# A decoder layer's feed-forward: the gate and the up unit of a pair multiplied chunk by chunk in turn

## The chip, the cores and the metric

The kernel runs on one core of one Trainium2 chip. The metric is the device time of one execution in microseconds; three executions of the kernel before took 565.81, 569.61 and 569.99 us, so the median is 569.61 us. TensorE (PE in the profile) multiplies, VectorE (DVE) and ScalarE (ACT) prepare its operands and read its results, SyncE (SP) issues nearly all loads, GpSimd (POOL) does little.

## The reference, cut to what matters

One step of a hybrid decoder layer for 256 prompt tokens and 8 sample tokens, 264 columns together. The layer begins and ends with a SwiGLU feed-forward, each with its own weights, and a mixer of pooling, sparse attention and cross-attention stands between:

```python
D_MODEL = 1024; D_FF = 2816

def swiglu_ffn(x, g, w_in, w_out):
    gate, up = jnp.split(rmsnorm(x, g) @ w_in, 2, axis=-1)
    return (jax.nn.silu(gate) * up) @ w_out

x = x + 0.5 * swiglu_ffn(x, ffn1_norm, ffn1_w_in, ffn1_w_out)
# mixer: h = rmsnorm(x) @ w_in; pooling, block-sparse attention, cross-attention; x = x + concat @ w_out
x = x + 0.5 * swiglu_ffn(x, ffn2_norm, ffn2_w_in, ffn2_w_out)
```

The change touches only the product with the feed-forwards' `w_in` (1024 x 5632: 22 column blocks of 128 for the gate, 22 for up).

## The kernel before, in words

Everything is fp32 input multiplied as three products of rounded parts: with x = x_hi + x_lo and w = w_hi + w_lo, a chunk takes w_hi·x_hi, w_hi·x_lo and w_lo·x_hi (`three`, lines 1471 to 1473). All three add into the same PSUM bank.

**Units.** The weights come in units of 512 KB, 128 partitions x 1024 elements. Of a feed-forward's first matmul a unit is one block of 128 output columns, with its 1024 input rows as eight chunks of 128. Units 0 to 43 are those of the first feed-forward: even ones a gate block, odd ones the up block that belongs to it. Units 94 to 137 are those of the second. Units 44 and on (138 and on) are what the program multiplies next. A pair is a gate unit and its up unit; pair p of the first feed-forward is units 2p and 2p + 1. One unit is 8 chunks x 3 = 24 matmuls, each 128x128 weights against 264 columns.

**Ring.** A unit passes through one of four slots (unit number modulo 4) of `raw`, `w_hi` and `w_lo`: SP loads `raw` (line 453) when DVE has finished with the slot's former unit (`lo_ready`); ACT rounds `raw` to `w_hi` (`split`, line 693) when the load has landed and PE has finished the slot's former unit (`w_used`); DVE takes the difference `w_lo` (line 994) and tells `lo_ready`; PE waits for `lo_ready` of the unit, and tells `w_used` with its last matmul.

**Loops.** The first six pairs of each feed-forward are written out. Pairs 6 to 21 run in hardware loops, `ffn_in_loop` on every engine, one iteration for two pairs (s = 0 and 1; banks 4, 5 and 6, 7). In the first feed-forward the loops are cut at iteration 6 for sixteen transposes. For each pair ACT does: `split` of the up unit of the next pair, `split` of the gate unit of the pair after next, then the silu (line 718). DVE does: the difference of that up unit, the gate's read from PSUM (`gate`, line 1030), the difference of that gate unit, the up's read from PSUM (line 1035, tells `gu_free`), and three more operations for the hidden rows (lines 1040, 1042, 1044). In the loop `split(n0 + 3 + 2s)` is the up unit of the next pair, and `split(n0 + 4 + 2s)` the gate unit that takes the slot which this pair's gate unit leaves. Each engine works in order. In the first feed-forward four iterations also carry two `m_lo` operations on DVE (line 1264) and two `m_hi` on ACT (line 842), for the memory tokens. SP's queue there also carries pages of the key cache and constants.

Of the kernel before, what the change touches and what calls it, by code (L numbers as in the profile page):

```python
# [15 lines left out]
P = 128  # L16
D = 1024
KT = D // P
# [4 lines left out]
N = NS + NP  # L23
# [15 lines left out]
RING = 4  # L39
# [8 lines left out]
U_IN, U_OUT = (U_FFN1, U_FFN2), (U_OUT1, U_OUT2)  # L48
LEAD = 2
GU_BANK, GU_BANK_2, ROW_BANK = 4, 0, 3  # L50
# [11 lines left out]
M_ORDER = (4, 5, 6, 7, 0, 1, 2, 3)  # L62
# [47 lines left out]
def layer(nc, a):  # L110

    ctx = ExitStack()
    with ctx:
# [17 lines left out]
        x_hi = place("x_hi", [P, KT, N], F32R)  # L131
        x_lo = place("x_lo", [P, KT, N], F32R)
# [116 lines left out]
        bank = [banks[:, i, :] for i in range(8)]  # L249
# [9 lines left out]
        hi_ready, lo_ready, w_used = sem("hi_ready"), sem("lo_ready"), sem("w_used")  # L259
# [1208 lines left out]
        def _(pe):  # L1468
            def three(out, lhs, rhs, start, stop):

                pe.matmul(out, lhs[0], rhs[0], start=start, stop=False)  # L1471
                pe.matmul(out, lhs[0], rhs[1], start=False, stop=False)  # L1472
                return pe.matmul(out, lhs[1], rhs[0], start=False, stop=stop)  # L1473

            def weights(slot, c0, c1):
                return w_hi[:, slot, c0:c1], w_lo[:, slot, c0:c1]
# [4 lines left out]
            def ffn_unit(f, i, j, k_at=None, b0=GU_BANK):  # L1481

                n = U_IN[f] + j
                pe.wait_ge(lo_ready, i * 4 + (n + 1))
                for idx, k in enumerate((range(KT), M_ORDER)[f]):
                    if k_at is not None:
                        pe.wait_ge(xlo_ready, k_at + idx + 1)
                    mm = three(bank[b0 + j][:, 0:N], weights(n % RING, k * P, (k + 1) * P),
                               (x_hi[:, k, :], x_lo[:, k, :]), idx == 0, idx == KT - 1)
                mm.then_inc(w_used, 1)  # L1490

            def ffn_unit_high_first(f, j):

                n = U_IN[f] + j
                pe.wait_ge(hi_ready, n + 1)
                for idx, k in enumerate(M_ORDER):
                    pe.matmul(bank[GU_BANK + j][:, 0:N], w_hi[:, n % RING, k * P:(k + 1) * P], x_hi[:, k, :], start=idx == 0, stop=False)  # L1497
                    pe.matmul(bank[GU_BANK + j][:, 0:N], w_hi[:, n % RING, k * P:(k + 1) * P], x_lo[:, k, :], start=False, stop=False)  # L1498
                pe.wait_ge(lo_ready, n + 1)
                for idx, k in enumerate(M_ORDER):  # L1500
                    mm = pe.matmul(bank[GU_BANK + j][:, 0:N], w_lo[:, n % RING, k * P:(k + 1) * P], x_hi[:, k, :],  # L1501
                                   start=False, stop=idx == KT - 1)
                mm.then_inc(w_used, 1)
# [12 lines left out]
            def ffn_in_loop(f, lo, hi):  # L1516
                with pe.Fori(lo, hi) as i:
                    for s in range(2):
                        pe.wait_ge(gu_free, i * 2 + (s + HT * f - 1))
                        for half in range(2):  # L1520
                            ffn_unit(f, i, 2 * s + half)

            hidden = lambda k: tuple(h[:, ds(k, 1), :].rearrange("p a n -> p (a n)") for h in (h_hi, h_lo))

# [151 lines left out]
            for half in range(2):  # L1676
                for j in range(2):
                    pe.wait_ge(lo_ready if half else first_lo, j + 1)
                    for k in range(4 * half, 4 * half + 4):
                        pe.wait_ge(xlo_ready, k + 1)  # L1680
                        mm = three(bank[GU_BANK + j][:, 0:N], weights(j, k * P, (k + 1) * P), (x_hi[:, k, :], x_lo[:, k, :]),
                                   k == 0, k == KT - 1)
# [5 lines left out]
            for t in range(3):  # L1688
                n, c0 = (NS, P, P)[t], (0, NS, NS + P)[t]
# [3 lines left out]
                mm = pe.matmul(bank[ROW_BANK][:, c0:c0 + n], ones[0:n, :], x_diag[0:n, t, 0:n], start=True, stop=True)  # L1693
# [10 lines left out]
            for j in range(4):  # L1704
                pe.wait_ge(lo_ready, U_MEM + j + 1)
                for t in range(2):
                    for kk in range(2):
                        k = 2 * j + kk
# [250 lines left out]
```

## Time and profile before

| | |
|---|---|
| median of 3 executions | 569.61 us (565.81 to 569.99) |
| profiled execution, its own time | 565.83 us |
| its span | 564.0 us |
| PE busy | 557.9 us (99%) |
| PE weight loads busy | 517.7 us (92%) |
| DVE / ACT busy | 396.1 us (70%) / 268.8 us (48%) |
| granted TensorE clock | 1.00 of full speed over the span |
| DMA | 128.40 MB, mean 228 GB/s |

The span is the profiled core's time from first to last instruction; 1.8 us of the execution's own 565.83 us lie outside. Matmuls are pipelined: the profile gives each 0.28 us, but one starts every 0.12 us, so PE's busy time covers the span without telling how well it is used, and the distance from start to start is the number to read. The times of the stages can be found by counting matmuls and weight splits.

### The profile page before, as it was taken

The page shows a single profiled execution, that of the slowest core. Times are in us where ns is not written, and L with a number is a line of the kernel's source. Part 1 is how long each engine was busy: PE and PEld are TensorE (multiplying, and loading weights), DVE is VectorE, ACT ScalarE, POOL GpSimd, SP SyncE. Part 2 cuts the span into 40 slices and gives each one's busy share as a digit, 9 for nine tenths or more (in the row PEclk, how much of TensorE's full clock was granted, in tenths as well). Part 3 has the DMA queues.
Part 4 walks back from the last instruction along what each step waited for, and adds up shares of the span by engine and source line. Part 5 has one row for each costly group of instructions (what it writes and reads, how often), then busy time and mean ns, then how long its engine had stood idle before and what let it go on. Part 6 is the DMA issues. An engine that isn't in the chain of part 4 may idle for free.

```text
span 564.0 us, 13419 instructions
## 1 busy us (share of the span) xinstructions
PE 557.9 (99%) x5103; PEld 517.7 (92%) x5103; DVE 396.1 (70%) x708; ACT 268.8 (48%) x421; POOL 17.7 (3%) x24
## 2 busy tenths in 40 slices
PE   9999999999999999999999999999999999999997
PEld 7999999999899998666776779999999999999996
DVE  4776878885588877799925584687977777564343
ACT  5843455444543337343634786475444443433331
POOL 1000000000000003000000000140000000000000
PEclk9999999999999999999999999999999999999999
DMA  8799999784568564899999973655776666465512
GB/s 231 200 281 289 259 313 294 227 256 146 200 213 271 210 201 142 296 342 383 363 299 378 375 285 130 170 176 162 213 200 190 179 184 187 147 222 173 174 66 78
DMA packets 133160, 128.40 MB, mean 228 GB/s; under 512 B 6616, under 2 KB 104047, under 8 KB 133111
## 3 DMA queue, kind: packets, MB, share of 16 engines
q1 hardware_dynamic: 132543, 127.24, 71.4%
q10 hardware_dynamic: 576, 0.61, 0.3%
q8 instruction: 26, 0.43, 0.3%
q14 instruction: 15, 0.12, 0.1%
HBM read 125.12 MB, written 2.83 MB: 227 GB/s over the span
## 4 chain that ended last, share of the span: by engine, by line
PE 96%; DVE 2%; DMA 1%; ACT 0%; issue 0%; SPq 0%
PE banks L1471 28%; PE banks L1472 27%; PE banks L1473 27%; PE banks L1479 3%; PE banks L1621 3%; PE banks L1898 2%; PE banks L1593 1%; PE banks L1848 1%; PE banks L1819 1%; DMA x_rows<-in_x_prompt 1%; DVE prob_pair L1414 0%; PE banks L1497 0%; PE banks L1501 0%; PE banks L1498 0%; PE banks L1884 0%
## 5 line engine op out<-in xcount | busy, mean ns | idle before, releaser
L693 ACT ACTIVATE w_hi<-raw 128x1024 fp32r<-128x1024 f32 x158 | 165.8, 1057 | 182.8 <-PE banks L1473 148.7
L994 DVE TENSOR_TENSOR w_lo<-raw,w_hi 128x1024 fp32r<-128x1024 f32 x158 | 193.7, 1232 | 77.9 <-ACT w_hi L693 76.3
L1471 PE MATMUL banks<-x_hi,w_hi 128*128 128x264 f32 x752 | 214.4, 285 | 0.0
L1472 PE MATMUL banks<-x_lo,w_hi 128*128 128x264 f32 x752 | 213.0, 283 | 0.0
L1473 PE MATMUL banks<-x_hi,w_lo 128*128 128x264 f32 x752 | 213.0, 283 | 0.0
L1471 PEld LDWEIGHTS banks<-x_hi,w_hi 128*128 128x128 f32 x752 | 141.6, 188 | 1.0 <-issue 0.6
L1472 PEld LDWEIGHTS banks<-x_lo,w_hi 128*128 128x128 f32 x752 | 141.7, 188 | 0.0
L1473 PEld LDWEIGHTS banks<-x_hi,w_lo 128*128 128x128 f32 x752 | 141.0, 188 | 0.0
L1471 PE MATMUL banks<-h_hi,w_hi 128*128 (+1 forms) x352 | 100.2, 285 | 0.0
L1473 PE MATMUL banks<-h_hi,w_lo 128*128 (+1 forms) x352 | 100.2, 285 | 0.0
L1472 PE MATMUL banks<-h_lo,w_hi 128*128 (+1 forms) x352 | 100.0, 284 | 0.0
L1472 PEld LDWEIGHTS banks<-h_lo,w_hi 128*128 128x128 f32 x352 | 66.5, 189 | 0.0
L1471 PEld LDWEIGHTS banks<-h_hi,w_hi 128*128 128x128 f32 x352 | 66.2, 188 | 0.3 <-ACT mem_kv L855 0.3
L1473 PEld LDWEIGHTS banks<-h_hi,w_lo 128*128 128x128 f32 x352 | 66.3, 188 | 0.0
L1005 DVE STREAM_TRANSPOSE kv<-kv 128x1024 f32<-128x1024 f32 x28 | 34.0, 1230 | 0.0
L718 ACT ACTIVATE sg<-sg 128x264 f32<-128x264 f32 x44 | 18.4, 417 | 32.7 <-DVE sg L1030 32.4
L1035 DVE TENSOR_TENSOR h_tmp<-banks,rstd 128x264 f32<-128x264 f32 x44 | 18.9, 429 | 21.1 <-PE banks L1473 21.0
L1471 PE MATMUL banks<-w_hi,x_hi 128*128 128x512 f32 x64 | 28.0, 438 | 0.3 <-ACT qp L780 0.3
L1473 PE MATMUL banks<-w_hi,x_lo 128*128 128x512 f32 x64 | 25.3, 395 | 0.0
L1472 PE MATMUL banks<-w_lo,x_hi 128*128 128x512 f32 x64 | 25.2, 394 | 0.0
L1044 DVE TENSOR_TENSOR h_lo<-h_tmp,h_hi 128x264 f32 (+1 forms) x44 | 19.1, 434 | 3.6
L1040 DVE TENSOR_TENSOR h_tmp<-sg,h_tmp 128x264 f32<-128x264 f32 x44 | 19.1, 433 | 2.2 <-ACT sg L718 0.9
(290 smaller groups left out, 510.0 us busy)
## 6 DMA issues: line engine op xcount, KB each, us to landing
raw<-in_ffn_w_in SPq DMA_DIRECT2D x86, 512.0 KB, 4.8
raw<-in_ffn_w_out SPq DMA_DIRECT2D x44, 512.0 KB, 4.3
kv<-in_cache_k SPq DMA_DIRECT2D x56, 256.0 KB, 5.1
kv<-in_cache_v SPq DMA_DIRECT2D x48, 256.0 KB, 6.2
raw<-in_w_in SPq DMA_DIRECT2D x12, 512.0 KB, 5.9
late_slot<-in_cache_v SPq DMA_DIRECT2D x16, 256.0 KB, 5.5
raw<-in_w_out SPq DMA_DIRECT2D x8, 512.0 KB, 7.6
raw<-in_mem_w_kv SPq DMA_DIRECT2D x4, 512.0 KB, 3.5
```

The lines of the kernel that those rows point to most:

```text
L693: act.activation(w_hi[:, n % RING, :], raw[:, n % RING, :], ACT.Copy).then_inc(hi_ready, 1)
L718: act.activation(sg[:, s, :], sg[:, s, :], ACT.Silu).then_inc(silu_ready, 1)
L994: vec.tensor_tensor(w_lo[:, n % RING, :], raw[:, n % RING, :], w_hi[:, n % RING, :].bitcast(F32), ALU.subtract).then_inc(lo_ready, 1)
L1005: vec.transpose(key_pair(g), key_pair(g)).then_inc(k_turned8, 1)
L1035: vec.tensor_tensor(h_tmp[:, s, :], bank[b0 + 2 * s + 1][:, 0:N], rstd[:], ALU.mult).then_inc(gu_free, 1)
L1040: vec.tensor_tensor(h_tmp[:, s, :], sg[:, s, :], h_tmp[:, s, :], ALU.mult).then_inc(hm_ready, 1)
L1044: vec.tensor_tensor(h_lo[:, ds(c, 1), :].rearrange("p a n -> p (a n)"), h_tmp[:, s, :], h_hi[:, ds(c, 1), :].rearrange("p a n -> p (a n)") ...
L1471: pe.matmul(out, lhs[0], rhs[0], start=start, stop=False)
L1472: pe.matmul(out, lhs[0], rhs[1], start=False, stop=False)
L1473: return pe.matmul(out, lhs[1], rhs[0], start=False, stop=stop)
L1479: return pe.transpose(out, in_, ident[0:k, 0:k])
L1621: mm = pe.matmul(bank[LG_BANK][32 * hp:32 * hp + 32, half * NP:(half + 1) * NP], q_cols[:, c0:c0 + 32], keys[:, 4 * hp + c], start=(b4 == ...
```

## The change

PE's loops no longer multiply the gate unit whole and then the up unit whole. For each of the eight chunks PE does the three matmuls of the gate unit into one bank, then the three of the up unit into the other. It therefore waits once, before the pair, until both units are ready, and both units tell `w_used` at the end of the pair, the gate unit three matmuls ahead of the up unit. The pairs 0 to 5 that are written out are as before; 16 pairs of each feed-forward change. No other engine's code is touched.

```diff
+            def ffn_both(f, i, s):
+
+                n = U_IN[f] + 2 * s
+                pe.wait_ge(lo_ready, i * 4 + (n + 2))
+                for idx, k in enumerate((range(KT), M_ORDER)[f]):
+                    for half in range(2):
+                        mm = three(bank[GU_BANK + 2 * s + half][:, 0:N], weights((n + half) % RING, k * P, (k + 1) * P),
+                                   (x_hi[:, k, :], x_lo[:, k, :]), idx == 0, idx == KT - 1)
+                        if idx == KT - 1:
+                            mm.then_inc(w_used, 1)
+
...
                 with pe.Fori(lo, hi) as i:
                     for s in range(2):
                         pe.wait_ge(gu_free, i * 2 + (s + HT * f - 1))
-                        for half in range(2):
-                            ffn_unit(f, i, 2 * s + half)
+                        ffn_both(f, i, s)
```

On PE, in the loop's body, this stood at the middle of a pair before (x_hi, x_lo the activations, w_hi, w_lo the weights; 264 columns; the rows before it are seven more trios of the gate unit):

```order
L1471 MATMUL banks<-x_hi,w_hi 128x264
L1472 MATMUL banks<-x_lo,w_hi 128x264
L1473 MATMUL banks<-x_hi,w_lo 128x264
L1484 REGISTER_ALU
L1471 MATMUL banks<-x_hi,w_hi 128x264 [waits lo_ready]
L1472 MATMUL banks<-x_lo,w_hi 128x264
L1473 MATMUL banks<-x_hi,w_lo 128x264
```

The gate unit ended there and the up unit began with its own wait for `lo_ready`. Now the pair begins as follows, and runs from there through sixteen trios with no wait between them:

```order
L1528 UNCONDITIONAL_BRANCH
L1528 ISA
L1495 ISA [waits gu_free]
L1471 MATMUL banks<-x_hi,w_hi 128x264 [waits lo_ready]
L1472 MATMUL banks<-x_lo,w_hi 128x264
L1473 MATMUL banks<-x_hi,w_lo 128x264
L1471 MATMUL banks<-x_hi,w_hi 128x264
L1472 MATMUL banks<-x_lo,w_hi 128x264
L1473 MATMUL banks<-x_hi,w_lo 128x264
```

The wait in the pair's middle is gone; the second trio here is the up unit's first chunk, and the one wait ahead of it asks for both units. The number of matmuls is the same.

## Rows read from the trace of the kernel before

**Rows 1.** The page: span, engine shares, and the chain that ended last.

```profile
span 564.0 us, 13419 instructions
PE 557.9 (99%) x5103; PEld 517.7 (92%) x5103; DVE 396.1 (70%) x708; ACT 268.8 (48%) x421; POOL 17.7 (3%) x24
...
PE 96%; DVE 2%; DMA 1%; ACT 0%; issue 0%; SPq 0%
```

**Rows 2.** Windows, columns as its first line; mixer output, second feed-forward's loop, its output.

```profile
core 0: us, PE busy (x) PEld busy (x) DVE busy (x) ACT busy (x) POOL busy (x), PEclk, DMA share, GB/s
...
348.00:362.00 14.00, 14.00 (x118) 14.00 (x117) 7.36 (x9) 7.26 (x9) 0.00 (x0) 1.00 0.72 209
420.00:480.00 60.00, 60.00 (x499) 60.00 (x498) 44.99 (x73) 25.17 (x31) 0.00 (x0) 1.00 0.62 180
500.00:550.00 50.00, 50.00 (x412) 50.00 (x412) 20.84 (x17) 17.56 (x17) 0.00 (x0) 1.00 0.47 160
```

**Rows 3.** Timeline of PE where a gate unit ends: start, duration, operation.

```profile
432.47 0.28 PE L1473 MATMUL banks<-x_hi,w_lo 128*128 128x264 f32 x1
432.59 0.28 PE L1471 MATMUL banks<-x_hi,w_hi 128*128 128x264 f32 x1
```

**Rows 4.** Timeline of ACT over the same pair; in brackets idle time before.

```profile
432.79 1.06 ACT L693 ACTIVATE w_hi<-raw 128x1024 fp32r<-128x1024 f32 x1 [1.84 <-PE banks L1473]
433.75 0.41 ACT L718 ACTIVATE sg<-sg 128x264 f32<-128x264 f32 x1
435.69 1.06 ACT L693 ACTIVATE w_hi<-raw 128x1024 fp32r<-128x1024 f32 x1 [1.52 <-PE banks L1473]
```

**Rows 5.** Timeline of DVE over the same pair.

```profile
432.84 0.43 DVE L1030 TENSOR_TENSOR sg<-banks,rstd 128x264 f32<-128x264 f32 x1
433.88 1.23 DVE L994 TENSOR_TENSOR w_lo<-raw,w_hi 128x1024 fp32r<-128x1024 f32 x1 [0.61 <-ACT w_hi L693]
435.69 0.43 DVE L1035 TENSOR_TENSOR h_tmp<-banks,rstd 128x264 f32<-128x264 f32 x1 [0.58 <-PE banks L1473]
...
437.57 1.23 DVE L994 TENSOR_TENSOR w_lo<-raw,w_hi 128x1024 fp32r<-128x1024 f32 x1
```

**Rows 6.** Timeline of DVE in an iteration with m_lo, first feed-forward.

```profile
95.42 0.43 DVE L1035 TENSOR_TENSOR h_tmp<-banks,rstd 128x264 f32<-128x264 f32 x1 [0.52 <-PE banks L1473]
...
97.04 0.87 DVE L1264 SCALAR_TENSOR_TENSOR m_lo<-banks,gains,m_hi 128x256 fp32r<-128x256 f32 x2
97.83 1.22 DVE L994 TENSOR_TENSOR w_lo<-raw,w_hi 128x1024 fp32r<-128x1024 f32 x1
```

**Rows 7.** Windows of line 1471 alone (first two), then of line 994 alone.

```profile
0.00:58.40 58.40, 36.79 (x128) 24.11 (x128) 1.00 0.91 253
...
365.25:400.66 35.41, 22.89 (x80) 15.10 (x81) 1.00 0.57 166
...
0.00:60.90 60.90, 19.37 (x16) 1.00 0.90 250
...
354.00:401.45 47.45, 19.74 (x15) 1.00 0.60 172
```

**Rows 8.** Timeline of PE at two places where a pair begins.

```profile
58.31 0.28 PE L1473 MATMUL banks<-x_hi,w_lo 128*128 128x264 f32 x1
58.57 0.39 PE L1471 MATMUL banks<-x_hi,w_hi 128*128 128x264 f32 x1
...
400.69 0.28 PE L1471 MATMUL banks<-x_hi,w_hi 128*128 128x264 f32 x1
```

**Rows 9.** Timeline of ACT and DVE ahead of these two places.

```profile
55.64 1.06 ACT L693 ACTIVATE w_hi<-raw 128x1024 fp32r<-128x1024 f32 x1 [6.01 <-DMA raw<-in_ffn_w_in]
57.37 1.06 ACT L693 ACTIVATE w_hi<-raw 128x1024 fp32r<-128x1024 f32 x1 [0.36 <-DMA raw<-in_ffn_w_in]
...
59.69 1.22 DVE L994 TENSOR_TENSOR w_lo<-raw,w_hi 128x1024 fp32r<-128x1024 f32 x1
...
400.25 1.22 DVE L994 TENSOR_TENSOR w_lo<-raw,w_hi 128x1024 fp32r<-128x1024 f32 x1
```

**Rows 10.** Waits from 17 to 85 us (total, times, longest); the page's loads.

```profile
ACT w_hi L693 <- DMA raw<-in_ffn_w_in: 18.8, 11, 6.0
...
raw<-in_ffn_w_in SPq DMA_DIRECT2D x86, 512.0 KB, 4.8
```

## The prediction

> **What bounds the kernel now.** I read the page first: its chain of work is PE for 96% and PE is busy for 99% [rows 1], so the reader should look for what makes PE's stream longer or shorter. Busy time can't tell that, because matmuls overlap; the windows can. In the loop of the second feed-forward 499 matmuls start or run in 60.00 us [rows 2]; two or three of these only hang over from before the window's start, so one starts every 60.00/497 = 0.121 us. Where a gate unit ends, the next unit's first matmul starts 0.12 us after the last one [rows 3]: there is no bubble between units. A pair is 48 matmuls, 48 x 0.1208 = 5.80 us, and PE does nothing but these. The other engines have slack: in that pair ACT sat idle 1.84 and 1.52 us until PE let go of a slot, DVE 0.61 and 0.58 us [rows 4, 5]. So a PE stall of any size goes straight into the end time, and there is hardly a bubble that the change could remove. The interesting question is how far ahead of PE the weights are, for the change moves two events: PE asks for the up unit 24 matmuls earlier, and lets go of the gate unit's slot 21 matmuls later.
>
> **Part 1, the matmuls: 0.** The count is unchanged, 16 pairs x 2 x 48 = 1536 of them in another order. The only new thing is that the bank changes after every third. The mixer's output and the feed-forward's output already change bank after every third (the loop over m in `outer`). Their rows give 14.00/116 = 0.1207 us for the first and 50.00/410 = 0.1220 us for the second [rows 2]. So the turn of the bank costs between 0 and 0.0012 us a matmul, 0 to +1.8 us in all. I take 0: the first of these two has fixed addresses, as the changed loop has, and the second reads its activations at an address out of a register. One register operation less in each pair (the middle wait) is hidden, as no bubble stands there [rows 3].
>
> **Part 2, the pair's wait in steady state: 0, but with little left.** Call T the moment at which ACT and DVE see the up unit's end. The last matmul started 0.32 us before the release was acted on (432.47 against 432.79) [rows 3, 4], so the next pair begins at T - 0.20, and the one after that at T + 5.60. By then both slots of the finished pair must hold new weights. The gate unit now ends three matmuls before, at T - 0.36. From there: ACT splits the new gate unit at T - 0.36; DVE starts its difference 1.09 us later as it did (432.79 to 433.88), at T + 0.73, and ends at T + 1.96 [rows 4, 5]. The gate's read and the silu (0.43 and 0.41 us) lie beside it: read from T - 0.31 to T + 0.12, silu to about T + 1.05, and then ACT splits the up unit, done near T + 2.1. DVE goes on with the up's read at T + 1.96; from there to the difference of the new up unit it took 437.57 - 435.69 = 1.88 us, so that starts at T + 3.84 and ends at T + 5.07 [rows 5]. PE wants it at T + 5.60. It holds by 0.5 us. Before, the gate's release started the first half of this chain 2.9 us earlier, and the up unit was wanted 2.9 us later. In four iterations of the first feed-forward the stretch from up's read to difference is 97.83 - 95.42 = 2.41 us, 0.53 us longer, for the two m_lo [rows 6]; there the margin is 0.0 us. I take 0 and keep up to 0.3 us for each of the four as a bound, +1.2 us.
>
> Behind the waiting PE stand the loads. SP issues the next load into a slot when its difference is done, so the up slot's is issued at about T + 5.2, that is T' - 6.4 for the pair two further on, whose release is 11.60 us later; it lands 4.8 us later in the median [rows 10], at T' - 1.6, and ACT wants it at T' + 1.05. Margin 2.6 us in the second feed-forward, less in the first, where key pages share the queues. PE's other wait, `gu_free`, asks for the pair before last: read by T + 2.4, wanted at T + 5.60.
>
> **Part 3, the two places where the weights are late: +3.2 us.** A stall lasts once: PE starts later by the amount, and everything after it shifts. What counts is the latest pair of each stage.
>
> First feed-forward: by count of line 1471, 128 = 16 units have begun before 58.40 us, so the matmul at 58.57 is unit 16's first, pair 8 [rows 7, 8]. By count of line 994, which begins with unit 2 (the first two are split in halves on another line), the difference that starts at 59.69 is the 16th, unit 17's [rows 7, 9]. It ends at 60.91. Today PE needs it only after unit 16, at 61.47. With the change pair 8 waits for it: start near 60.96 instead of 58.57, **+2.39 us**. It is that late because unit 16's load was: ACT waited 6.01 us for it [rows 9], and unit 17 comes behind. Pair 6 would wait as well, under a microsecond, but that lies inside the 2.39. For pair 9, two units later, PE arrives at 60.96 + 5.80 = 66.76, and by the chain of part 2 the units of pair 10 are there 0.5 us ahead.
>
> Second feed-forward: from 365.25 us on, 80 = 10 firsts, units 94 and 97 to 105 (95 and 96 go by other lines), so 400.69 is unit 106's start [rows 7, 8]. The 15th difference since unit 93's ends before 401.47 (400.25 + 1.22): unit 107's [rows 7, 9]. So pair 6 starts near 401.52 instead of 400.69, **+0.83 us**. The differences behind it are early again.
>
> Between the stages nothing gives it back: PE's row in the chain is 96% and it waits nowhere for long [rows 1].
>
> **Sum.** 0 + 0 + 2.39 + 0.83 = +3.2 us. Against the profiled execution's 565.83 us (span 564.0 and 1.8 outside) this is 569.0 us. That execution is at the low end of the three shown; their median is 3.8 us above. Against the median the sum gives 569.61 + 3.2 = **572.8 us**, +0.56%.
>
> **What the Trainium skill says.** "TensorE: Matmul & The Clock Gate", under "Wait — 56ns, not 53.3ns?", gives the warm distance as columns/2.4 + 2.5 ns, by which an estimate for 264 columns is 112.5 ns; the trace shows 121 ns [rows 2], so it disagrees here, and by that rule 1536 matmuls would have 12.7 us to gain if banks were the reason. "Perfetto Trace Analysis", under "Matmuls", wants groups to rotate through banks so that one's evacuation overlaps the next group; this speaks mildly against the change, which reads gate and up after one shared end. By that rule the sum would stay, as two more banks are in work meanwhile and the trace agrees that the reads are short (0.43 us each) [rows 5].
>
> **Rivals.**
> - *The same bank is what holds a matmul back.* At the full clock, 2.4 GHz, 264 columns are 110 ns; 10.8 ns of each 120.8 are unexplained. If adding into one bank again and again were their cause, a bank change at each third matmul would remove a third: 1536/3 x 10.8 = 5.5 us, and at best all, 16.6 us. That gives 567.3 down to 556.2 us. Against it: the two stages that already turn banks run at 120.7 and 122.0 ns [rows 2]. 4%, taken at its lower end, 558 us. The skill's page above names the smaller floor that this rival leans on.
> - *The lateness is absorbed.* If in most executions the latest unit of the first feed-forward is a gate unit, or the stall is met by one that stood there anyway, the 2.39 us shrink towards 0. ACT's 18.8 us of waits for loads [rows 10] show that lateness there depends on loads, and the spread of 4 us between executions may be the same. Then 569.61 + 0.8 = 570.4 us. 15%.
> - *The ring has lost its lead (slower).* Now four slots hold just two pairs and nothing is ahead. The place is the up unit's chain of part 2; from a margin of 0.5 us on, every delay repeats in each of 16 or 32 pairs. A load that lands 1.1 us later than the ring allows (7.5 us from issue instead of 4.8 already leaves nothing), or a chain 0.6 us longer than my rows say, costs 0.3 us in 32 pairs: +9.6 us, 582.4 us; in the first feed-forward alone half, 577.6 us. For it: the key pages in the queue until iteration 6, and the margin of 0.0 with m_lo. Against it: by my rows the chain closes, and its links are all measured. 14%.
> - *The change does nothing.* Not possible in PE's order; but if the loops' waits were all met early, it would read as the second rival without its 0.8 us. 3%, 569.6 us.
>
> **Chances and range.** My forecast 60%, absorbed 15%, lead lost 14%, banks 4%, nothing 3%, and 4% for what I don't see. One per cent, 5.7 us, is about what a measurement of this kernel tells from no change. The forecast lies within it, but executions differ by 4 us, so I put 8 of its 60 points above +1%. Faster by over 1%: 4% (banks). Within 1%: 52 + 15 + 3 + 4 = 74%. Slower by over 1%: 8 + 14 = 22%. The range takes in the forecast read against the low executions (569.0), the absorbed case with it (567.5), the bounds of parts 1 and 2 above (572.8 + 1.8 + 1.2 = 575.8) and half of the lead-lost cases: 567.5 to 577.6 us.
>
> **What would show it.** The first matmul of pair 8 should start near 61.0 us right after a difference, with a PE gap of 2.4 us before it, and one of 0.8 us before pair 6 of the second feed-forward. Within the loops matmuls should still start every 0.121 us with no gap between pairs; DVE should show the chain gate, difference, up, difference packed, with about 0.5 us idle per pair, and ACT's splits both right after a pair's end. Gaps of equal size at each pair would mean the lead is lost; a distance near 0.117 or below, that the bank matters; no gap near 61 us, that the lateness was absorbed.

## The result, and the profile after

| | before | changed |
|---|---|---|
| median of 12 executions | 566.56 us | 571.94 us |
| lowest and highest | 565.62 to 569.99 | 570.20 to 574.56 |
| ratio, 95% interval | | 1.0083 (1.0060 to 1.0106) |
| profiled execution, its own time | 565.83 us | 574.49 us |
| its span | 564.0 us | 572.7 us |

The change makes the kernel slower by 0.83%, some 4.7 us (3.4 to 6.0). The forecast was +0.56% and 572.8 us, in a range of 567.5 to 577.6 us; the median over more executions of before turned out 3 us lower than that of the three known ahead, and the two medians above lie 5.4 us apart. The profiled execution of the change is one of its slow ones, and that of before one of its fast ones, so their spans differ by 8.7 us and not all of that belongs to the change.

The page of the changed kernel, to be read against [rows 1]:

```profile
span 572.7 us, 13387 instructions
PE 565.1 (99%) x5103; PEld 523.6 (91%) x5103; DVE 396.0 (69%) x708; ACT 264.8 (46%) x421; POOL 17.7 (3%) x24
...
PE 82%; DVE 8%; DMA 3%; issue 3%; ACT 2%; SPq 0%; DVEq 0%; ACTq 0%
...
L1471 PE MATMUL banks<-x_hi,w_hi 128*128 128x264 f32 x752 | 215.7, 287 | 1.2 <-DVE w_lo L994 1.2
```

PE has the same 5103 matmuls and is busy for 99% as before: its busy time only grew with the span. Two things are new. DVE, ACT and the loads hold 13% of the chain that ended last, where they held 3%: the chain now runs through late weights. And PE now waited for `w_lo` for 1.2 us, where no such wait stood before.

**Where the 8.65 us are.** The release of each unit dates its end, so the two traces can be laid side by side:

| stretch, by units | before | changed | more |
|---|---|---|---|
| start to the end of unit 11 | 46.71 | 51.11 | +4.40 |
| 12 to 43, first loops | 94.79 | 96.76 | +1.97 |
| 44 to 105, output, mixer, unlooped pairs | 259.07 | 259.10 | +0.03 |
| 106 to 137, second loop | 92.80 | 95.04 | +2.24 |
| 138 to 159, output | 64.43 | 64.44 | +0.01 |

(Numbers are starts of last matmuls, in us.) The changed code is in the second and fourth row only: +4.2 us there. (The profile of before has a delay of its own in the second row: in [rows 8] pair 8 starts 0.26 us after the last matmul and its second matmul 0.23 us later, 0.25 us in all over the usual distances, and e4's and e11's profiles, whose first loops are those of before, take 94.55 us there.) The 4.40 us at the start come ahead of any changed instruction.

**The longer pair.** The second loop in the same window, before and then changed (columns: window, its length, then busy time and count of PE, PEld, DVE, ACT, POOL, PE's granted clock, DMA share, GB/s):

```profile
425.00:485.00 60.00, 60.00 (x499) 60.00 (x498) 45.05 (x73) 24.51 (x31) 0.00 (x0) 1.00 0.62 183
```

```profile
425.00:485.00 60.00, 60.00 (x492) 60.00 (x492) 43.75 (x71) 23.91 (x31) 0.00 (x0) 1.00 0.60 176
```

Seven matmuls fewer are in the window of 60 us, at the same granted clock and with no gap. Over ten pairs in the middle of either loop, a pair lasts 5.800 us before and 5.880 us changed, 122.5 ns from matmul to matmul instead of 120.8. 32 pairs x 0.080 = 2.56 us: over half of what the change costs, and in the forecast it stood at 0.

**The late weights.** PE at pair 6 of the first feed-forward, which the forecast named and gave no cost of its own, and then at the two pairs where it put its stalls, pair 8 of the first feed-forward and pair 6 of the second, against [rows 8]:

```profile
51.11 0.28 PE L1473 MATMUL banks<-x_hi,w_lo 128*128 128x264 f32 x1
51.48 0.39 PE L1471 MATMUL banks<-x_hi,w_hi 128*128 128x264 f32 x1
...
63.22 0.28 PE L1473 MATMUL banks<-x_hi,w_lo 128*128 128x264 f32 x1
63.91 0.39 PE L1471 MATMUL banks<-x_hi,w_hi 128*128 128x264 f32 x1 [0.41 <-DVE w_lo L994]
64.14 0.29 PE L1472 MATMUL banks<-x_lo,w_hi 128*128 128x264 f32 x1
...
406.97 0.28 PE L1473 MATMUL banks<-x_hi,w_lo 128*128 128x264 f32 x1
407.99 0.39 PE L1471 MATMUL banks<-x_hi,w_hi 128*128 128x264 f32 x1 [0.74 <-DVE w_lo L994]
408.22 0.28 PE L1472 MATMUL banks<-x_lo,w_hi 128*128 128x264 f32 x1
```

and DVE just ahead of them, against [rows 9]:

```profile
62.64 1.22 DVE L994 TENSOR_TENSOR w_lo<-raw,w_hi 128x1024 fp32r<-128x1024 f32 x1
...
406.72 1.22 DVE L994 TENSOR_TENSOR w_lo<-raw,w_hi 128x1024 fp32r<-128x1024 f32 x1
```

The difference of the up unit ends at 407.94 and PE's first matmul starts at 407.99, 0.05 us behind; from 407.09, where it would have come without the wait, that is 0.90 us. The second matmul then comes 0.23 us later instead of 0.12, as after every stall: 1.0 us in all, 0.83 forecast. At 63.91 it is 0.57 + 0.11 us, and at 51.48 another 0.25 + 0.11 us: together 1.04 us, or 0.8 more than the 0.25 us that the profile of before lost at pair 8, where 2.39 was forecast. PE was 4.9 us later here than in the profile of before (63.22 against 58.31 us), 4.4 of it from the start, while the loads, which nobody had held up, were some 3 us later (the unit's difference ended at 63.86 instead of 60.91).

**The chain in steady state** held. ACT and DVE in one pair of the second loop, against [rows 4, 5]:

```profile
443.16 1.06 ACT L693 ACTIVATE w_hi<-raw 128x1024 fp32r<-128x1024 f32 x1 [3.56 <-PE banks L1473]
444.12 0.41 ACT L718 ACTIVATE sg<-sg 128x264 f32<-128x264 f32 x1
444.44 1.05 ACT L693 ACTIVATE w_hi<-raw 128x1024 fp32r<-128x1024 f32 x1
```

```profile
443.16 0.43 DVE L1030 TENSOR_TENSOR sg<-banks,rstd 128x264 f32<-128x264 f32 x1 [0.62 <-PE banks L1473]
444.25 1.23 DVE L994 TENSOR_TENSOR w_lo<-raw,w_hi 128x1024 fp32r<-128x1024 f32 x1 [0.66 <-ACT w_hi L693]
445.40 0.42 DVE L1035 TENSOR_TENSOR h_tmp<-banks,rstd 128x264 f32<-128x264 f32 x1
...
447.27 1.23 DVE L994 TENSOR_TENSOR w_lo<-raw,w_hi 128x1024 fp32r<-128x1024 f32 x1
```

ACT's two waits of 1.84 and 1.52 us have become one of 3.56 us, and both splits follow the pair's end. With T = 443.52 the last difference ends at 448.50, T + 4.98; forecast T + 5.07. PE asks for it at T + 5.68 and passes without a gap. In the iterations with m_lo the pair's second matmul came 0.02 to 0.04 us late, three times, so the margin of 0.0 us was read rightly too. The longer pair helped by 0.08 us, which the forecast had not counted: in the profile of e12 (below), with the same waits and releases and a pair of 5.80 us, these three pairs last 0.10 to 0.13 us longer than their neighbours, and in that of e6, which lets the gate's slot go two matmuls later still, 0.20 to 0.27.

**The start.** The first rows of PE, before and changed:

```profile
5.76 2.13 PE L1479 MATMUL banks<-ident,x_rows 8*128 8x8 f32 x12 [0.26 <-DMA x_rows<-in_x_prompt]
7.73 0.83 PE L1668 MATMUL banks<-ones 128*128 128x128 f32 x6
8.50 2.16 PE L1479 MATMUL banks<-ident,x_rows 8*128 8x8 f32 x12
```

```profile
6.15 3.32 PE L1479 MATMUL banks<-ident,x_rows 8*128 8x8 f32 x12 [0.51 <-DMA x_rows<-in_x_prompt]
9.26 1.49 PE L1678 MATMUL banks<-ones 128*128 128x128 f32 x6
10.68 3.35 PE L1479 MATMUL banks<-ident,x_rows 8*128 8x8 f32 x12
...
16.69 0.42 PE L1472 MATMUL banks<-x_lo,w_hi 128*128 128x264 f32 x1
16.91 0.42 PE L1473 MATMUL banks<-x_hi,w_lo 128*128 128x264 f32 x1
```

The same transposes take 3.32 us instead of 2.13, and matmuls of 264 columns start every 220 ns until 17.4 us, which is 264 columns at 1.2 GHz; in the trace of before the first ones start every 120 ns. The granted clock reads 1.00 in both windows, and yet the trace knows better: its record of that clock begins, at full speed, only at 5.2 us in the profile of before and at 17.4 us in that of the change, and from there on the distances are halved. Ahead of a record the column shows 1.00 all the same, so the 1.00 "over the span" in the table of the profile before does not hold for its first 5.2 us either: until then matmuls on ones start every 213 ns, and later ones every 111 ns. Before the first transpose PE stood waiting for the inputs, with a distance of 0.93 us from the last matmul on ones instead of 0.55.

This is a matter of the execution and not of the change. Of the fourteen profiles here four, of before and of changed kernels alike in their first 12 units, have the late record (17.0 to 17.4 us; the change, e3, e5 and e10), and end unit 11 at 50.9 to 51.1 us; those with an early one and ten matmuls on ones end it at 46.7 to 47.1. The twelve times of before fall into heaps, seven at 565.6 to 567.1 and four at 569.6 to 570.0 us, and those of the change likewise, six at 570.2 to 571.3 and two at 574.5 to 574.6. Heap against heap the change costs 4.9 us (from middle to middle of the lower ones) and 4.6 us. Not all of the spread is the start: the other four of the change, 572.6 to 574.2 us, have a mean granted clock of 0.990 to 0.994 on record, and one of before lies apart at 568.53. No such execution was profiled, so where they lost their time is open.

### The profile page after: what moved, and what is told of

The parts are those of the page before. It is cut to its first block, busy times and chain, and to the rows that moved or that the text cites. A ratio compares the mean times of both kernels' runs of the same rounds, so it can differ in the third digit from the quotient of the medians.

```text
span 572.7 us, 13387 instructions
## 1 busy us (share of the span) xinstructions
PE 565.1 (99%) x5103; PEld 523.6 (91%) x5103; DVE 396.0 (69%) x708; ACT 264.8 (46%) x421; POOL 17.7 (3%) x24
## 4 chain that ended last, share of the span: by engine, by line
PE 82%; DVE 8%; DMA 3%; issue 3%; ACT 2%; SPq 0%; DVEq 0%; ACTq 0%
PE banks L1471 24%; PE banks L1472 23%; PE banks L1473 23%; PE banks L1479 4%; PE banks L1631 3%; DVE w_lo L994 2%; DMA raw<-in_ffn_w_in 2%; PE banks L1908 2%; PE banks L1603 1%; ACT w_hi L693 1%; PE banks L1858 1%; PE banks L1829 1%; DVE h_tmp L1040 1%; DMA x_rows<-in_x_prompt 1%; DVE sg L1030 1%
## 5 line engine op out<-in xcount | busy, mean ns | idle before, releaser
L1030 DVE TENSOR_TENSOR sg<-banks,rstd 128x264 f32<-128x264 f32 x44 | 19.0, 431 | 22.4 <-PE banks L1473 22.3
```

Source lines behind the costliest of these rows:

```text
L1030: vec.tensor_tensor(sg[:, s, :], bank[b0 + 2 * s][:, 0:N], rstd[:], ALU.mult).then_inc(gate_ready, 1)
```

## The experiments

The theory going in (A): two costs, stalls where weights are late, and 5 ns for each turn of the bank. The rivals are in the expectations. The diffs are shortened; `order` is the feed-forward's own order of chunks, and `...` stands for arguments left out.

**e1: wait for both, multiply unit by unit.**

```diff
-                for idx, k in enumerate(order):
-                    for half in range(2):
-                        mm = three(... idx == 0, idx == KT - 1)
+                for half in range(2):
+                    for idx, k in enumerate(order):
+                        mm = three(... idx == 0, idx == KT - 1)
+                    mm.then_inc(w_used, 1)
```

> PE waits for both units of a pair, but multiplies the gate unit whole and then the up unit whole, as before the change; it tells w_used after each. The trace of the change shows two things: stalls at three pairs (gaps of 0.25, 0.58 and 0.90 us over the usual distance), and matmuls that start every 122.5 ns in the loops instead of 120.8. Theory A (both are real and separate: the stalls come of waiting for both units, the longer distance of the turn of the banks): here the gaps at pair 6 of each feed-forward and at pair 8 of the first stay (about 0.9 us in the second), the distance in the loops goes back to 120.8 ns, and a pair in the loop lasts 5.80 us. Rival B (the longer distance comes of the late release of the gate's slot or of the pair's wait, not of the order of the matmuls): the distance stays above 122 ns.

Measured: 569.07 us median against 568.20 of before beside it, ratio 1.0027 (1.0000 to 1.0054). A pair lasts 5.800 us. The stalls stay. In this profile the full clock came early, at 6.0 us. PE at pair 6 and pair 8 of the first feed-forward:

```profile
46.92 0.28 PE L1473 MATMUL banks<-x_hi,w_lo 128*128 128x264 f32 x1
47.94 0.39 PE L1471 MATMUL banks<-x_hi,w_hi 128*128 128x264 f32 x1 [0.74 <-DVE w_lo L994]
...
59.53 0.28 PE L1473 MATMUL banks<-x_hi,w_lo 128*128 128x264 f32 x1
61.49 0.39 PE L1471 MATMUL banks<-x_hi,w_hi 128*128 128x264 f32 x1 [1.68 <-DVE w_lo L994]
```

0.90 and 1.84 us over the usual 0.12, and 1.0 us with the restart in the second feed-forward. The difference that pair 8 waited for ends at 61.44 us, 0.53 us later than in the profile of before, as its load was later. Units 12 to 43 take 97.51 us, 2.72 more than before; units 106 to 137 1.01 more. So waiting for both costs 3.7 us in this execution, and the distance has nothing to do with the wait. The ratio of 1.0027 alone would not show it: its interval begins at no difference, and seven of the 13 executions of before beside it lie at 568.2 us and above, five of these with a mean granted clock of 0.990 to 0.994. Theory A stands so far, rival B falls as far as the wait goes; here the gate's slot is let go early, so the late release is left to e2 and e12.

**e4: the banks turn, nothing else.**

```diff
-                    mm = three(bank[b0 + j][:, 0:N], ..., idx == 0, idx == KT - 1)
+                    odd = idx % 2 if other else 0      # other: only in the second feed-forward's loop
+                    mm = three(bank[b0 + j - 4 * odd][:, 0:N], ..., idx < 2 if other else idx == 0,
+                               idx >= KT - 2 if other else idx == KT - 1)
```

> The kernel before, with its order of matmuls and its waits; in the second feed-forward's loop alone the odd chunks of each unit are added into another bank, four lower, that nobody reads, so that part of the sum is left out. Bank changes after every third matmul, the weight slot and all else stay. Theory A (the turn of the bank costs 5 ns each): the loop's pairs last 5.88 us, as with the change. Rival C (what costs is going from one weight slot to the other, or meeting the same activations six times in a row): they last 5.80 us.

```profile
425.00:485.00 60.00, 60.00 (x499) 60.00 (x499) 45.05 (x73) 24.48 (x31) 0.00 (x0) 1.00 0.63 183
```

499 matmuls in the window, as before; 5.800 us a pair, and 565.80 us in one execution. The turn of the bank costs nothing. Theory A falls in its second half.

**e5: the change's order, one bank.**

```diff
-                        mm = three(bank[GU_BANK + 2 * s + half][:, 0:N], ...
+                        mm = three(bank[GU_BANK + 2 * s + (1 if f else half)][:, 0:N], ...
```

> The change, but in the second feed-forward both units of a pair are added into the up unit's bank, so that the gate's own sum is left out. The order of weights and activations is that of the change, with no bank change within a pair. Theory A: the loop's pairs go back to 5.80 us. Rival C: they stay at 5.88 us. The gap of 0.9 us before pair 6 of the second feed-forward stays under both.

```profile
425.00:485.00 60.00, 60.00 (x492) 60.00 (x491) 43.90 (x72) 23.73 (x31) 0.00 (x0) 1.00 0.61 177
```

492 and 5.880 us, the change's number without a turn of the bank (its one execution, whose full clock came late, took 574.66 us). What costs is the order of the operands.

**e6: a turn after each matmul.**

```diff
+                    for q in range(3):
+                        for half in range(2):
+                            mm = pe.matmul(bank[GU_BANK + 2 * s + half][:, 0:N], w_[q // 2], x_[q % 2], ...
```

> The change with a turn after each matmul instead of each third: gate and up unit alternate matmul by matmul, so 48 bank changes in a pair instead of 16. Theory A, 5 ns for each bank change: 32 more changes, a pair lasts 5.88 + 0.16 = 6.04 us, and the loops together 32 x 0.16 = 5.1 us longer. If the cost is per weight slot change: the same. If it is one of the pattern of the instruction stream only: near 5.88 us.

```profile
425.00:485.00 60.00, 60.00 (x492) 60.00 (x492) 44.33 (x74) 23.35 (x31) 0.00 (x0) 1.00 0.61 178
```

5.880 us again, 571.52 us in one execution. Three times as many turns between slots and banks cost nothing more. That excludes any price per turn of bank or slot. Common to the change, e5 and e6 is that each chunk of activations is read six times in a row, that the weights turn between the slots, and that the two slots are let go together. The next four runs part these.

**e2: turns of four chunks.** Gate chunks 0 to 3, up 0 to 3, gate 4 to 7, up 4 to 7 (of the feed-forward's own order).

```diff
-                for idx, k in enumerate(order):
-                    for half in range(2):
+                for part in range(0, KT, 4):
+                    for half in range(2):
+                        for idx in range(part, part + 4):
```

> The change with turns of four chunks: four chunks of the gate unit, four of the up unit, then the other four of each. PE waits for both, and both slots are told at the pair's end, as in the change. The turn of the banks alone cost nothing, nor did the wait for both; both orders that mixed the units cost 0.080 us a pair, whether they turned 16 or 48 times. Theory D (what costs is that the same activation chunk is read six times in a row instead of three): here no chunk is read more than three times in a row, so a pair lasts 5.80 us. Rival E (the late release of the gate's slot, by which ACT and DVE work at other moments of the pair, costs PE the 0.080 us): it stays at 5.88 us. The gap before pair 6 of the second feed-forward, 0.9 us, stays under both.

```profile
425.00:485.00 60.00, 60.00 (x497) 60.00 (x497) 44.30 (x72) 25.10 (x31) 0.00 (x0) 1.00 0.62 180
```

5.813 us, 569.43 us in one execution. The late release can account for 0.013 us at most, not for 0.080; rival E falls. Not quite 5.800 either, and the sequence of chunks has jumps here that it had not before.

**e9: the up unit's chunks shifted by four.**

```diff
+                        if half:
+                            k = order[(idx + KT // 2) % KT]
```

> The change with the same turns after every third matmul, but the up unit takes its chunks in an order shifted by four, so that no two neighbouring trios read the same activation chunk. The sum is complete. Theory D (six reads in a row of the same chunk cost): 5.80 us a pair. Rival E (late release) and rival F (going from one unit's weights to the other's costs): 5.88 us.

```profile
425.00:485.00 60.00, 60.00 (x495) 60.00 (x494) 44.65 (x74) 23.26 (x30) 0.00 (x0) 1.00 0.61 181
```

5.840 us, 570.60 us in one execution: between the two answers. Neither theory D in its simple form nor F fits; no chunk is read six times in a row, yet half of the cost is there.

**e11: each chunk of activations twice, in the order of before.**

```diff
+                    kx = M_ORDER[idx // 2 * 2] if twice else k      # twice: only in the second loop
-                               (x_hi[:, k, :], x_lo[:, k, :]), ...
+                               (x_hi[:, kx, :], x_lo[:, kx, :]), ...
```

> The kernel before; in the second feed-forward's loop each second chunk's activations are replaced by those of the chunk before it, so that half of the products are not the reference's. Weights, slots, banks, waits and releases are as before; only the same activation chunk is read six times in a row. Orders measured so far, per pair: unit by unit 5.800 us, turns of four chunks 5.813, turns of one chunk with the up unit's chunks shifted 5.840, turns of one chunk 5.880 (also with 48 turns, also with one bank). Theory D (six reads in a row of one chunk cost): the pair lasts clearly over 5.80 us, 5.86 to 5.88 if it is the whole cause. Rival F (mixing the two units' weights costs): 5.80 us.

```profile
425.00:485.00 60.00, 60.00 (x497) 60.00 (x496) 44.76 (x74) 24.73 (x31) 0.00 (x0) 1.00 0.63 183
```

5.827 us (566.37 us in one execution). Only which activation chunks are read differs from the kernel before, and the distance moves. But six reads in a row are a third of the 0.080, not the whole of it.

**e12: weights and banks turn, activations in the order of before.**

```diff
+                for pass_ in range(2):
+                    for idx, k in enumerate(order):
+                        half = (idx + pass_ + 1) % 2
+                        mm = three(bank[GU_BANK + 2 * s + half][:, 0:N], weights((n + half) % RING, k * P, (k + 1) * P), ...
```

> The pair in two passes over the eight chunks, in the order of activations that the kernel before has (each chunk three times, then the next), but with the weights' slot and the bank turning after each trio: the first pass takes every second chunk of each unit, the second pass the others. The sums are complete; the release is late as in the change. Theory D (the sequence of activations alone sets the distance): 5.80 us a pair, or 5.81 as with turns of four chunks, which releases late too. Rival F (turning between the units' weights costs): 5.84 us or more.

```profile
425.00:485.00 60.00, 60.00 (x499) 60.00 (x498) 44.78 (x73) 23.34 (x31) 0.00 (x0) 1.00 0.62 183
```

499 and 5.800 us (569.00 us in one execution). Slot and bank turn nearly as often as in the change, each unit's weights come in jumps, both slots are let go late, and the old distance is back to the nanosecond. Together: e12 changes all but the sequence of activation chunks and costs nothing; e11 changes that sequence alone and costs 0.027 us.

The single distances say the same more sharply. In these profiles the 48 distances of a pair of the second loop, from 115 to 132 ns, come back pair after pair to within 2 ns. Position by position, e1, e4 and e12 have those of before to within 2 ns, and e5 and e6 those of the change to within 1 ns, while before and the change differ by up to 13 ns. Kernels with one sequence of activation chunks have one pattern, whatever their banks and slots do. The one check that is missing is the change's exact sequence on the old order of weights; so that the sequence makes all of the 0.080 us with no part of the turning slots is what these patterns say, and no run isolates it.

Which property of the sequence counts is open: six in a row, neighbours four apart and repeated chunks cost 0.080, 0.040 and 0.027 us, and none of the properties named here gives all three. That a chunk is read many times in a row is not it by itself. In the mixer's output of the kernel before, one chunk is read 24 times in a row, at mean distances of 120.0 to 121.7 ns in the four units of 348 to 362 us. In the second feed-forward's output it is also 24 times, and there the mean distance of a unit is 120.8 to 124.1 ns, in a series that repeats every eight units. The slots repeat every four units, the banks every unit, and the contents of weights and chunks do not repeat, so what is left with a period of eight is where the chunk that is read lies in memory.

**e10: 200 of 264 columns.**

```diff
-                            ffn_unit(f, i, 2 * s + half)
+                            ffn_unit(f, i, 2 * s + half, cols=(N, 200)[f])
```

> The kernel before; in the second feed-forward's loop each matmul takes 200 of the 264 columns, so that 64 columns of gate and up are not computed there. At the full clock, 2.4 GHz, 264 columns are 110.0 ns and 200 are 83.3. Theory G (columns set the distance, with a fixed addition of 10.8 ns for each matmul): matmuls start every 94 ns within a unit. Rival H (the issue of a weight load and a matmul sets it, whatever the columns): they stay at 120.8 ns. PE may have to wait for the weights between units, since ACT and DVE keep their pace; the distance within a unit is what counts. If H holds, an order of matmuls can cost time through what is issued, not through what is computed.

```profile
432.15 0.27 PE L1473 MATMUL banks<-x_hi,w_lo 128*128 128x200 f32 x1
432.26 0.28 PE L1471 MATMUL banks<-x_hi,w_hi 128*128 128x200 f32 x1
```

5.360 us for 48 matmuls, 111.7 ns each, and 562.93 us for the one execution, whose full clock came late (by the ends of unit 11 an early one would have made it some 4 us shorter, an estimate). Neither 94 nor 120.8: a quarter fewer columns saved 9.1 ns where their time at 2.4 GHz is 26.7 ns. So columns alone don't set the distance even at 264; something beside them, that 64 columns move by a third of their own time, holds a stream of weight load and matmul pairs at over 110 ns. That leaves room for an effect of how operands are read, but shows no mechanism.

**e3: the change only in pairs 12 to 21.**

```diff
-                        ffn_both(f, i, s)
+                        if lo >= M_TURN_AT:
+                            ffn_both(f, i, s)
+                        else:
+                            for half in range(2):
+                                ffn_unit(f, i, 2 * s + half)
```

(and the second feed-forward's loop is cut at iteration 6 too).

> The change only in iterations 6 to 10 of both feed-forwards' loops (pairs 12 to 21), where the weights are seconds of a microsecond ahead; pairs 6 to 11 go unit by unit as before. Theory A (the stalls at pairs 6 and 8 come of weights that are late only at the loop's beginning): no gap there, since PE asks as before; only the longer pair remains, 20 pairs x 0.080 = 1.6 us, so +1.6 us against the kernel before, or +0.3%. Rival: a gap moves to the first changed pair, and the sum stays near the +4.7 us of the change.

("Seconds of a microsecond" there should read "microseconds".) Median 567.46 us against 566.43 us, ratio 1.0008 (0.9978 to 1.0037), an interval that holds both no difference and the expected 1.6 us. Heap against heap it is clearer: eight of ten executions lie at 567.05 to 567.81 us, the middle at 567.44, and of before nine of 13 at 565.7 to 567.3 us, the middle at 565.93: +1.5 us. The other two took 571.4 and 571.6 us; the profiled one is among them and ends unit 11 at 50.90 us, 4.1 us late, which is the whole distance of the two heaps. The pairs up to 11 have no gap, none moved to pair 12, and units 106 to 137 take 93.56 us, 0.76 more than before for ten longer pairs. The stalls belong to the loop's first pairs alone.

**e7 and e8: sixteen matmuls on ones instead of ten, on the kernel before and on the change.**

```diff
-EARLY_PAIRS, AWAKE, AWAKE_2 = 16, 10, 3
+EARLY_PAIRS, AWAKE, AWAKE_2 = 16, 16, 3
```

> The kernel before with 16 instead of 10 of the matmuls on ones that stand ahead of the first transposes. The profile of the change shows TensorE at its lower level at the start: the transposes took 3.32 us for twelve where they took 2.13 before, and matmuls of 264 columns started every 220 ns until 17.4 us, and PE was 4.4 us later after the first six units than in the profile of before. Theory S (the two levels of the times, 565.6 to 567.1 and 568.5 to 570 us, are starts with and without the full clock, and six more matmuls keep PE busy until the inputs land): nearly all executions lie at the lower level, median near 566.3 us. Rival: the two levels come of something else, and the times split as before or rise by up to 1.3 us (six matmuls of 0.213 us), as the inputs wait for PE.

> The change with the same 16 matmuls on ones. Under theory S both kernels start alike and their difference is free of the start: the two stalls and the longer pairs. From traces: second feed-forward 0.96 + 1.28 us, first 1.28 us and a stall of 0.8 to 2.4 us, so 4.3 to 5.9 us over the kernel before with the same start; and all times near 571 us with little spread. Rival: the spread stays at 4 us.

```profile
1.00 6.68 PE L1662 MATMUL banks<-ones 128*128 128x128 f32 x32 [1.00 <-POOL ones L658]
7.61 2.16 PE L1479 MATMUL banks<-ident,x_rows 8*128 8x8 f32 x12
```

This is e7's start: no wait before the transposes, 2.16 us for them, and the last matmuls on ones already 111 ns apart instead of 213. In e8 also they are at the full distance. e7's times are 566.29 to 568.21 us with one of 570.90 us among 12, median 567.56 against 566.10 of before, ratio 1.0013 (0.9992 to 1.0034). The transposes begin 1.85 us later than those of before shown above, and that is the rival's price; the median of 566.3 us that theory S expected is missed. Nor do the counts show the upper heap gone: it has one of 12 here, and of the 17 executions of before beside it only two, at 569.8 and 570.2 us. That the start makes the heaps rests on the profiles instead: e3's above, and the records of the clock.

e8 lies at 572.00 to 573.57 us in 5 executions, ratio 1.0107 (1.0079 to 1.0135); against e7 the medians differ by 5.3 us, inside the expected 4.3 to 5.9. The two profiles show that this is partly luck: e8's loops take 5.6 us more than e7's, its start 1.4 us less, as its full clock came at 3.9 us and e7's at 7.0, and the stretch between its loops 1.2 us more, for which no cause was looked for. No version here beats the kernel before.

## Why the prediction was right, and where not

The time lies in the range, and sign and size class are as forecast: slower, by less than 1%. That it also lies within 0.9 us of the 572.8 us is luck: the level under the forecast was 3 us too high, and the forecast cost, 3.2 us, too low against a measured 4.7 (5.4 between the medians). Of its steps:

- **What bounds:** right. PE's stream is the whole time; stage by stage the difference appears only where PE's own distance or a PE wait changed, and nothing was given back (0.03 us between the loops).
- **Part 1, the matmuls, 0: wrong.** This term is 32 x 0.080 = 2.56 us, outside even its bounds of 0 to +1.8 us. The step failed in its list of what is new: it named only the bank, which indeed costs 0 (e4), and compared with stages that turn banks. It did not see that the order of the activation chunks is new as well (e11, e12). Those stages could not tell, since each has its own sequence of activations; that the units of the one go at 120.8 to 124.1 ns by chunk, with banks and clock alike, was a hint in the profile of before.
- **Part 2, steady state, 0: right,** to 0.1 us in the chain and at most 0.04 us in the m_lo iterations of the change itself (0.10 to 0.13 us in e12, whose pair is the 5.80 us that the forecast reckoned with; the bound was 0.3). The rival of the lost lead, 14%, asked for a margin below zero. In the second feed-forward the margin was 0.7 us.
- **Part 3, +3.2 us: right in both places; the second size held, the first depends on the execution.** Second feed-forward: 0.96 us net for 0.83; the difference is the restart, 0.11 us. First, forecast 2.39 us: pairs 6 and 8 together lose 0.8 us more than in the profile of before in the change, and 1.2 us in e5, the two profiles with a late full clock. Where it came early they lose 1.2 (e6), 1.5 (e12), 2.1 (e2), 2.2 (e9) and 2.7 us (e1). What the profile of before could not show is this spread. After a late clock PE arrives 4.4 us later, and the loads are then about 3 us later only; with an early one the loads themselves come at different times. The rival of absorbed lateness described that in part, and put too much on it.
- **Sum:** 2.56 + 0.96 + between 0.7 and 2.7 gives 4.2 to 6.2 us for a measured 4.7. The forecast of 3.2 is no further off because a missed 2.56 us stands against a first stall that is smaller in most executions profiled.
- **The level:** the four microseconds between executions were thought to be perhaps those of loads. For the larger part they are the start, and the median of three happened to sit in the upper heap.
- **The range:** its lower end is given as the absorbed case at the low level, but 565.83 + 0.8 is 566.6 us and not 567.5. The result is far from either.
- **The rival of the bank** fell by e4 and not only by comparison. The Trainium skill's rule of columns/2.4 + 2.5 ns ("TensorE: Matmul & The Clock Gate", "Wait — 56ns, not 53.3ns?") gives 112.5 ns at 264 columns and, as an estimate, 85.8 at 200; measured are 120.8 and 111.7, so the trace differs, more so with fewer columns. The same page of the Trainium skill, under "Back-to-back issue gap", calls that rule the isolated gap and has the spacing in a stream of weight loads and matmuls set by both together; e10 agrees in kind.

## What to carry to other kernels

Turning between two accumulations buys nothing where PE already runs without bubbles, and it asks for both weights at once: in a ring of four that is half the ring, and the price appears wherever the ring has not yet got ahead. Before calling a reordering of matmuls free, list all operands whose order changes, the moving one too, and compare 60 us windows by count: 7 matmuls in 499 were more than half of the cost. And lay two traces side by side by stage before explaining their difference, since half of this one lay ahead of the first changed instruction. Where times fall into heaps, compare heap with heap.

## What was not expected of the hardware

- The sequence in which the moving operand's chunks are read moves the distance of matmuls: 121.4 ns against 120.8 where it alone was changed (e11), and 122.5 in the change, e5 and e6, all at the same clock. Bank and weight slot, turned every third matmul, do not (e4, e12: 120.8 ns), nor does turning them after each one add to it (e6: 122.5 ns).
- Single distances run from 115 to 132 ns in a pattern that repeats from pair to pair to within 2 ns, and is the same in kernels with the same sequence of chunks.
- With 264 columns matmuls are 120.8 ns apart, with 200 columns 111.7 ns (e10).
- After each of the stalls at pairs 6 and 8 the second matmul comes 0.23 us after the first instead of 0.12, in every profile that has them.
- In four of fourteen profiles TensorE is at 1.2 GHz until 17.0 to 17.4 us: matmuls of 264 columns start every 220 ns, and 264/1.2 is 220. The record of the granted clock begins there, and the column ahead of it reads 1.00. In the profile of the change this accounts for 4.4 us.
